# Hybrid decoder layer: weights cast straight into the ring, down projection by tokens, attention placed beside the FFN

## What was changed

- The weights come in one tensor in which each unit stands as it will lie in the ring. There is no cast to scratch ahead of the tiles: in the first tiles (number t from 0) GpSimd's queue casts each unit straight from f32 in DRAM into its ring slot. A third of the units is stored to scratch by SyncE in tile 1, a third in tile 2, a third in tile 3 (the second to the fourth tile); from the tile behind that on a unit is loaded from scratch.
- The down projection has the hidden activations as weights and the down weights as moving data, so the result stands by tokens. It goes in two halves of 512 channels; the first is copied to SBUF (`y2s`), the second stays in PSUM. The transposes `y2` are gone, and the norm adds two sums of squares.
- Attention has memory of its own (`rA`), so that it can run beside the delta rule and the FFN; more waits name single buffers instead of the end of a stage. The residual tile `xh` has one buffer instead of two.
- All places are new, with `PERIOD` 274.2 instead of 296.2, and tiles 0 and 1 have places of their own (`HEAD_OF`, left out here, as most of `PLACES_OF`).

```diff
+DW_FC = (8, 8, 6)
...
-PERIOD = 296.2
+PERIOD = 274.200
...
-at.3.3@5=-175.59 at.2.6@0=-173.41 at.2.7@7=-164.76 at.3.4@6=-164.51 at.3.5@2=-164 at.3.6@3=-162.17 at.3.7@1=-160.27 dn.0.0.0=-158.34 dn.1.0.0=-158.03
...
-dn.2.12.0=-9.93 dn.3.11.0=-6.97 dn.2.13.0=-6.72 dn.3.12.0=-3.97 dn.2.14.0=-3.47 dn.3.13.0=-0.51 dn.2.15.0=-0.26 ma.0@67=0 dn.3.14.0=2.62 dn.2.16.0=3.12
...
+at.3.4@6=-56.493 at.2.7@5=-55.121 at.3.5@5=-52.061 dn.1.17.0=-48.877 dn.0.22.0=-46.843 dn.1.18.0=-46.402 dn.2.0.0=-44.496 dn.1.19.0=-39.296 dn.2.1.0=-38.104
+at.3.6@3=-34.055 dn.2.2.0=-31.955 at.3.7@2=-30.630 dn.1.22.0=-30.500 dn.3.0.0=-29.045 dn.2.4.0=-23.709 dn.3.1.0=-20.988 dn.2.5.0=-16.869 dn.3.2.0=-12.334
+dn.2.6.0=-8.468 dn.3.4.0=-8.260 dn.2.7.0=-7.244 dn.3.5.0=-6.974 dn.3.6.0=-6.217 dn.2.8.0=0.059 dn.3.7.0=1.154 dn.3.8.0=4.230 dn.2.9.0=4.619 ma.0@61=6.833
...
+def _how(u):
+
+    t, n = u
+    kept = 1 + NAMES.index(n) % 3
+    return "cast" if t < kept else "keep" if t == kept else "load"
...
+def _add_transfers():
+
+    sp, pool = {}, AT["POOL"]
+    for u in UNITS:
+        i = UNIT_NO[u]
+        free = USES[UNITS[i - NSLOT]][1] + 1.0 if i >= NSLOT else -2e6
+        how = _how(u)
+        if how == "load":
+            sp["ld", *u] = free + 1e-4 * i
+        else:
+            pool["ld", *u] = (free if i >= NSLOT else -1e6 + 1 + 0.01 * i) + 1e-4 * i
+            if how == "keep":
+                sp["st", *u] = USES[u][0] + 1e-4 * i
+    po = AT["POOL"]
+    for t in range(NTILES):
+        for b in range(NB):
+            if t:
+                sp["xn", t, b] = AT["ACT"]["xA", t, b] - 12.0
+            sp["xl", t, b] = po["po", "p2", t - 1, b] + 9.0 if t else -1e6 + 20
+            sp["out", t, b] = po["po", "p2", t, b] + 3.0
+    AT["SP"] = sp
+
+
+_add_transfers()
...
-        xh = [v3(sb(f"xh{i}", NB * D), NB, D) for i in range(2)]
+        xh = v3(sb("xh", NB * D), NB, D)
...
-        sc = [v3(at_byte(rN, 2048 * i, 512, F32), 2, 256) for i in range(2)]
+        sc = [v3(at_byte(rA, 2048 * i, 512, F32), 2, 256) for i in range(2)]
-        y2T = v3(at_byte(rF, 0, 4096, F32), KC, T)
+        y2s = v3(at_byte(rF, 0, 2048, F32), NB, 512)
...
-            def dw(t, oc, hf):
-                n = t * 8 + oc
-                w.wait_ge(*unit_in(t, f"dn{oc // 2}{hf}"))
-                wd = v3(slot(t, f"dn{oc // 2}{hf}"), 11, 256)
-                if hf == 0:
-                    p = take(BANK["dw", t, oc, 0], (V_yd if oc % 2 else A_yd).at("y", t * 4 + oc // 2))
-                else:
-                    p = ps[BANK["dw", t, oc, 0]]
-                for f in range(11):
-                    fc = 11 * hf + f
+            def dw(t, hf, c, b):
+                w.wait_ge(*unit_in(t, f"dn{hf}{c}"))
+                wd = v3(slot(t, f"dn{hf}{c}"), DW_FC[c], 512)
+                if c == 0:
+                    freed = (A_sq.at("q", SQ_NO["p2", t, b]), V_po.at("y", PO_NO["p2", t, b])) if hf else (V_y0.at("c", t * NB + b),)
+                    take(BANK["dw", t, hf, 0, b], *freed)
+                p = ps[BANK["dw", t, hf, 0, b]]
+                for f in range(DW_FC[c]):
+                    fc = 8 * c + f
                     w.wait_ge(*G_hid.at("h", t * NPAIR + fc))
-                    i = mm(out=p, lhsT=wd[:, f, (oc % 2) * 128:(oc % 2) * 128 + 128], rhs=hidT[:, fc, :], start=fc == 0, stop=fc == NPAIR - 1)
-                i.then_inc(*P_dw.up("ab"[hf]))
-
-            def y2(t, b):
-                p = take2(BANK["y2", t, b], V_po.at("y", PO_NO["p2", t, b]))
-                w.wait_ge(*A_yd.at("y", t * 4 + 3))
-                w.wait_ge(*V_yd.at("y", t * 4 + 3))
-                for oc in range(8):
-                    i = pe.transpose(out=p[:, blk(oc)], in_=y2T[:, oc, blk(b)], identity=ident)
-                i.then_inc(*P_y2.up("t"))
+                    i = mm(out=p, lhsT=hidT[:, fc, blk(b)], rhs=wd[:, f, :], start=fc == 0, stop=fc == NPAIR - 1)
+                i.then_inc(*P_dw.up(f"{hf}{c}{b}"))
 
...
-            def post(kind, t, b):
-                n = PO_NO[kind, t, b]
+            def square(kind, t, b):
+                k = SQ_NO[kind, t, b]
                 if kind == "pw":
                     w.wait_ge(*P_wo.at("h1", t * NB + b))
+                    src, total = ps2(BANK["wo", t, b]), pw_ss[:, b:b + 1]
                 else:
-                    w.wait_ge(*P_y2.at("t", t * NB + b))
-                k = SQ_NO[kind, t, b]
-                if k:
-                    w.wait_ge(*A_sq.at("q", k - 1))
-                if n > 1:
-                    w.wait_ge(*V_pv.at("v", n - 2))
-                fn(out=jk, in_=ps2(BANK["wo" if kind == "pw" else "y2", t, b]), func=AF.Square, accum_out=po_ss[n % 2][:, :]).then_inc(*A_sq.up("q"))
+                    hf = int(kind == "p2")
+                    if hf:
+                        w.wait_ge(*P_dw.at(f"12{b}", t))
+                    else:
+                        w.wait_ge(*V_y0.at("c", t * NB + b))
+                    src, total = ps[BANK["dw", t, 1, 0, b]] if hf else y2s[:, b, :], p2_ss[:, hf, b:b + 1]
+                if t:
+                    w.wait_ge(*V_pv.at("v", PO_NO["pw" if kind == "pw" else "p2", t - 1, b]))
+                w.wait_ge(*A_sq.at("q", k - 1))
+                fn(out=jk[:, 0:src.shape[-1]], in_=src, func=AF.Square, accum_out=total).then_inc(*A_sq.up("q"))
 
             def up(t, pr, two):
                 n = t * NPAIR + pr
...
-            def dw(t, oc, hf):
-                if hf and oc % 2:
-                    w.wait_ge(*P_dw.at("b", t * 8 + oc))
-                    cp(out=y2T[:, oc, :], in_=ps[BANK["dw", t, oc, 0]]).then_inc(*V_yd.up("y"))
+            def dw(t, b):
+                w.wait_ge(*P_dw.at(f"02{b}", t))
+                cp(out=y2s[:, b, :], in_=ps[BANK["dw", t, 0, 0, b]]).then_inc(*V_y0.up("c"))
...
-                stt(out=yt[n % 2], in0=ps2(BANK["wo" if kind == "pw" else "y2", t, b]), scalar=r[:, 0:1], in1=(g2w if kind == "p2" else g1w)[:, :],
-                    op0=ALU.mult, op1=ALU.mult).then_inc(*V_po.up("y"))
+                if kind == "pw":
+                    i = stt(out=yt[n % 2], in0=ps2(BANK["wo", t, b]), scalar=r[:, 0:1], in1=g1w[:, :], op0=ALU.mult, op1=ALU.mult)
+                else:
+                    w.wait_ge(*V_y0.at("c", t * NB + b))
+                    stt(out=yt[n % 2][:, 0:512], in0=y2s[:, b, :], scalar=r[:, 0:1], in1=g2w[:, 0:512], op0=ALU.mult, op1=ALU.mult)
+                    i = stt(out=yt[n % 2][:, 512:1024], in0=ps[BANK["dw", t, 1, 0, b]], scalar=r[:, 0:1], in1=g2w[:, 512:1024], op0=ALU.mult, op1=ALU.mult)
+                i.then_inc(*V_po.up("y"))
...
-            def cast(names_):
-
-                for n in names_:
-                    for f, src in unit_src[n]:
-                        pool.dma_start(out=f(wsc[n]), in_=src).then_inc(d_cast[cast_of[n]], 16)
+            def ld(t, n):
+                u = UNIT_NO[t, n]
+                if u >= NSLOT:
+                    w.wait_ge(*unit_done(u - NSLOT))
+                    if UNITS[u - NSLOT][1] == "kvg":
+                        w.wait_ge(*P_k.at("k", UNITS[u - NSLOT][0]))
+                    if u - NSLOT in kept:
+                        w.wait_ge(*unit_kept(u - NSLOT))
+                pool.dma_start(out=wring[u % NSLOT][:, 0:UNIT_LEN[n]], in_=unit_src(n)).then_inc(d_wc[u % NSLOT], 16)
...
             def xl(t, b):
-                if t >= 2:
-                    w.wait_ge(d_o[b], 16 * (t - 1))
-                sp.dma_start(out=xh[t % 2][:, b, :], in_=xrow(x, t, b)).then_inc(d_x[t % 2][b], 16)
+                if t:
+                    w.wait_ge(d_o[b], 16 * t)
+                sp.dma_start(out=xh[:, b, :], in_=xrow(x, t, b)).then_inc(d_x[b], 16)
 
             def out_(t, b):
                 w.wait_ge(*G_po.at("x", PO_NO["p2", t, b]))
-                sp.dma_start(out=xrow(out, t, b), in_=xh[t % 2][:, b, :]).then_inc(d_o[b], 16)
+                sp.dma_start(out=xrow(out, t, b), in_=xh[:, b, :]).then_inc(d_o[b], 16)
...
-            def load(upto):
-                while nxt[0] < min(upto, len(UNITS)):
-                    u = nxt[0]
-                    n = UNITS[u][1]
-                    if u >= NSLOT:
-                        w.wait_ge(*unit_done(u - NSLOT))
-                    w.wait_ge(d_cast[cast_of[n]], cast_n[cast_of[n]])
-                    sp.dma_start(out=wring[u % NSLOT][:, 0:unit_len[n]], in_=wsc[n]).then_inc(d_w[u % NSLOT], 16)
-                    nxt[0] += 1
+            def ld(t, n):
+                u = UNIT_NO[t, n]
+                w.wait_ge(*unit_done(u - NSLOT))
+                if UNITS[u - NSLOT][1] == "kvg":
+                    w.wait_ge(*P_k.at("k", UNITS[u - NSLOT][0]))
+                if u - NSLOT in kept:
+                    w.wait_ge(*unit_kept(u - NSLOT))
+                w.wait_ge(*unit_kept(kept_of[n]))
+                sp.dma_start(out=wring[u % NSLOT][:, 0:UNIT_LEN[n]], in_=wsc[n]).then_inc(d_w[u % NSLOT], 16)
+
+            def keep(t, n):
+                w.wait_ge(*unit_in(t, n))
```

(142 more changed lines are left out.)

717 lines of the change are left out of this document (405 added, 312 removed), and 5 rows, old and new, of the table KINDS.

## The computation

```python
D_MODEL, BATCH, SEQ = 1024, 16, 2048
ATTN_Q_HEADS, ATTN_KV_HEADS, ATTN_HEAD_DIM, WINDOW = 8, 2, 64, 128
DN_HEADS, DN_HEAD_DIM, DN_CONV = 4, 128, 4
D_FF, FFN_CONV = 2816, 3
...
def hybrid_mixer(h, w_in, dn_conv_w, dn_a_log, dn_dt_bias, dn_norm_w, attn_sinks, rel_bias, w_attn_branch, w_dn_branch, w_out):
    b, s, _ = h.shape
    proj = h @ w_in
    splits = np.cumsum(IN_SPLIT_SIZES)[:-1].tolist()
    aq, ak, av, dqkv, dz, dbeta, da, gate_a, gate_d = jnp.split(proj, splits, axis=-1)
    y_attn = sliding_window_gqa(...)          # window 128, relative bias, a sink per head
    y_dn = gated_deltanet(...)                # causal conv, L2 norm, delta rule, gated RMS norm
    merged = jax.nn.sigmoid(gate_a) * (y_attn @ w_attn_branch) + jax.nn.sigmoid(gate_d) * (y_dn @ w_dn_branch)
    return merged @ w_out


def conv_ffn(h, w_up, conv_w, w_down):
    u = causal_depthwise_conv(h @ w_up, conv_w)
    gate, val = jnp.split(u, 2, axis=-1)
    return (jax.nn.gelu(gate, approximate=True) * val) @ w_down


def reference(x, c, ...):
    mod = silu(c) @ ada_w[l] + ada_b[l]
    sh1, sc1, g1, sh2, sc2, g2 = [m[:, None, :] for m in jnp.split(mod, N_MOD, axis=-1)]
    u = rms_norm(h, norm_mix_pre[l]) * (1.0 + sc1) + sh1
    y = hybrid_mixer(u, ...)
    h = h + g1 * rms_norm(y, norm_mix_post[l])
    u = rms_norm(h, norm_ffn_pre[l]) * (1.0 + sc2) + sh2
    y = conv_ffn(u, ffn_w_up[l], ffn_conv_w[l], ffn_w_down[l])
    h = h + g2 * rms_norm(y, norm_ffn_post[l])
```

## Where the time went without the edit

| | |
|---|---|
| measured times | 2698.11, 2949.2 and 2695.84 us; median 2698.11 us |
| profiled execution, span of its slowest core | 2695.4 us |
| TensorE busy | 2276.1 us (84%) |
| VectorE, ScalarE, GpSimd busy | 1663.1 (62%), 1452.6 (54%), 1273.9 us (47%) |
| transfers by hardware queue | 304.13 MB, 34.3% of the 16 engines' span |
| transfers by software queue (the casts) | 44.06 MB, 15.5% of it |

### Profiler output for the unedited kernel

The page is one execution under the profiler, slowest core; times in us unless marked ns, Lnnn a source line. Parts: engine busy times, 40 slices in busy tenths (PEclk is TensorE's granted clock), DMA queues, the critical chain, the costliest instruction groups (busy, mean ns, idle before and its releaser), DMA issues.

```text
span 2695.4 us, 48579 instructions; the slowest of 8 cores (2692.0 to 2695.4 us)
## 1 busy us (share of the span) xinstructions
PE 2276.1 (84%) x14394; PEld 1251.1 (46%) x14394; DVE 1663.1 (62%) x2942; ACT 1452.6 (54%) x3175; POOL 1273.9 (47%) x1225
## 2 busy tenths in 40 slices
PE   3545597999969997999979997999969997999697
...
PEclk8767798999989998999979998899989999899899
DMA  9999999735413362235413362225513362224242
GB/s 132 163 149 159 154 192 176 145 108 170 157 56 124 116 207 95 95 112 177 150 64 124 118 198 95 95 94 171 175 48 132 106 207 106 79 97 147 94 140 87
DMA packets 133096, 351.29 MB, mean 130 GB/s; under 512 B 17731, under 2 KB 84460, under 8 KB 114412
## 3 DMA queue, kind: packets, MB, share of 16 engines
q1 hardware_dynamic: 56908, 304.13, 34.3%
q0 software_dynamic: 75936, 44.06, 15.5%
...
## 4 chain that ended last, share of the span: by engine, by line
PE 67%; DVE 13%; issue 7%; ACT 4%; POOL 4%; DMA 2%; another core or an unknown queue 2%; DVEq 1%; POOLq 0%; ACTq 0%; SPq 0%
PE ps L919 33%; PE ps L1172 10%; PE ps L1148 3%; DVE rN L1609 2%; DVE nm L1613 2%; PE ps L959 2%; PE ps L1121 2%; PE ps L1135 2%; DMA rH<-ada_w 2%; PE ps L909 1%; PE ps L1067 1%; PE ps L901 1%; PE ps L1071 1%; PE ps L1057 1%
## 5 line engine op out<-in xcount | busy, mean ns | idle before, releaser
L919 PE MATMUL ps<-uT,wr 128*128 128x512 bf16 x4928 | 1136.8, 382 | 39.6 <-DVE rF L1754 12.5
L919 PEld LDWEIGHTS ps<-uT,wr 128*128 128x128 bf16 x4928 | 473.0, 98 | 569.3 <-issue 62.6
L1172 PE MATMUL ps<-rH,wr 128*128 128x512 bf16 x1408 | 322.0, 381 | 21.8 <-POOL rH L1959 21.8
L1967 POOL TENSOR_TENSOR rF<-rF 128x511 f32<-128x511 f32 x176 | 223.4, 1270 | 159.5 <-DVE rF L1757 143.0
L1576 DVE SCALAR_TENSOR_TENSOR rN<-ps,vec,rN 128x509 f32<-128x509 f32 (+2 forms) x288 | 212.6, 747 | 61.2 <-ACT hdn L1295 41.1
L1959 POOL TENSOR_TENSOR rH<-rF 128x512 bf16<-128x512 f32 x176 | 223.3, 1271 | 56.4 <-ACT rF L1428 41.0
L1172 PEld LDWEIGHTS ps<-rH,wr 128*128 128x128 bf16 x1408 | 135.2, 98 | 174.7 <-issue 28.6
L1870 POOL TENSOR_TENSOR rN<-dqk 128x512 bf16<-128x512 bf16 x64 | 65.7, 1038 | 272.4 <-ACT dqk L1299 211.8
L1953 POOL TENSOR_TENSOR xh<-xh,rH 128x1024 f32<-128x1024 f32 x64 | 150.5, 2353 | 61.2 <-DVE rH L1741 50.4
L1946 POOL TENSOR_TENSOR por<-por,half 128x1 f32<-128x1 f32 x64 | 35.2, 553 | 297.5 <-DVE por L1732 297.4
L1749 DVE SCALAR_TENSOR_TENSOR rF<-ps,vec,rF 128x511 f32<-128x511 f32 x176 | 131.0, 744 | 67.3 <-ACT hff L1415 67.0
...
## 6 DMA issues: line engine op xcount, KB each, us to landing
...
```

Of the source, the lines that this page charges most:

```text
L919: i = mm(out=p, lhsT=wu[:, kc, c0:c0 + 128], rhs=uT[t % 2][:, kc, :], start=kc == 0, stop=kc == KC - 1)
L1172: i = mm(out=p, lhsT=wd[:, f, (oc % 2) * 128:(oc % 2) * 128 + 128], rhs=hidT[:, fc, :], start=fc == 0, stop=fc == NPAIR - 1)
L1967: tt(out=acc, in0=acc, in1=fft[pr % 2][:, 1:T], op=ALU.add).then_inc(*G_up.up("v"))
```

## Expected

From tile 2 on, matmuls were taken as the limit except in a thin attention stretch, and the beginning as limited by transfers. 2698 - 154 (seven tile steps) - 20 (start) = 2524 us; likeliest 2525, range 2455 to 2600.

## Measured

Run time went down by 3.6%.

The changed kernel took 2598.49 us (median; 2595.61 to 2604.25) against 2696.98 us before in the same measurement: a ratio of 0.9637, 95% interval 0.9623 to 0.9652, so 3.6% faster. Some executions of every kernel are some per cent longer, with a lower clock on one die; the ratios and intervals leave them out, the medians do not. The profiled execution has a span of 2594.1 us on its slowest core. The forecast was 2525 us with a range of 2455 to 2600: the time lies in the range, 1.5 us from its end, and the gain was 98.5 us where 173 were forecast.

A forecast was written before the change was run, and what follows sets the result against it.

The forecast's parts named there:

- Attention beside the FFN: Next tile's attention, run before its delta rule, keeps TensorE busy only 20.3 of 40 us at clock 0.65; it moves over the FFN.
- The transposes: Down projection: its 176 matmuls per tile stay, and only the 4.2 us of transposes into token order go.
- 22 us per tile: Gain taken per tile step from attention over the FFN and dropped transposes, with some idle time staying.
- up to 27 of 40 us of the thin stretch: Attention stretch before the next tile's delta rule: 20.3 us busy are 13 us at full clock, so up to 27 can go.
- Seven equal steps: Seven tile steps each gain the same 22 us, giving 154 us.
- stalls behind the casts: GpSimd stalls behind its own loads, counted as +10 us against the earlier start.
- The start: Transfer-limited beginning: without the way through scratch it is 30 us earlier, less 10 us of stalls, so 20 us won.
- The rate of casts: Casts from contiguous rows write about 165 MB per ms against 106 before, so a full pass takes 190 us.
- The way to the other side: Casts stay at the old rate, three passes take 890 us, GpSimd blocks: about 2720 us; slower given 0.04.

## Review

### Why the prediction was right, and where its terms missed

The forecast was 2525 us (2455 to 2600), from 154 us won in seven tile steps by laying attention over the FFN and dropping the transposes, and 20 us won at the start. Measured were 2598.5 us, ratio 0.9637 (0.9623 to 0.9652). In the traces the seven steps gave 47 us and the start 56 us, with 2 us lost behind the last down projection. Both effects of the forecast were there, but their sizes were wrong in opposite ways: the seven steps gave 107 us less than forecast and the start 36 us more. That the time still lies in the range, by 1.5 us, is luck.

**The main cause.** Two things made the gain. First, the start: the first down projection ended at 579 instead of 635 us, 56 us won. Second, the steady tiles: 288 to 292 us instead of 300 to 306 for tiles 3 to 6 (numbers from 0; a tile is counted from the end of one down projection to the next), 55 us won. Tiles 1, 2 and 7 and what stands behind them gave 10 us back; the spans differ by 101 us.

**Attention beside the FFN: right in kind.** The forecast said that the next tile's attention leaves TensorE thinly used ahead of the FFN, and would fit beside it. In tile 4 of the kernel before, the stretch from the output projection to the FFN has TensorE busy for 30.8 of 51 us at a clock of 0.74; in the changed kernel it is busy for 29.4 of 41 us at 0.79, the attention transposes wait 2.6 instead of 9.1 us, and the FFN stretch runs at 1.00 instead of 0.96. With the second half of the attention of tiles 3 to 7 put ahead of the FFN of the tile before each, the five steps took 105.8 us more, and the kernel 2707 us, as long as before (ratio 1.0002). So the placing is worth at least the steady gain in this order of steps. It is not shown to be all of it, since that run packs the attention closer than the kernel before did. In tile 4 TensorE's busy time fell by 6.7 us (4.2 the transposes, 2.6 the output projection at a higher clock) and its idle time by 7.3; waits of the attention transposes fell by 6.5 us, the wait of the down projection for the hidden activations by 3.0, and others grew. The wait of the down projection may have gone with its new form or with the finer waits; that was not tried apart. Full clock is the level of 2.4 GHz; a figure such as 0.79 or 0.74 mixes it with the level of 1.2 GHz. It stood at 0.74 where TensorE was busy for 30.8 of 51 us, at 0.79 for 29.4 of 41, and at 1.00 in the FFN stretch, busy for 146.9 of 152. The Trainium skill, TensorE: Matmul & The Clock Gate, "What's actually happening", says that a gate passes part of the clock's pulses by how busy the array has been. These stretches agree.

**The transposes: right.** The forecast let their 4.2 us per tile count in full. Adding 32 of the same size per tile (4.1 us) made the span 31 us longer, against 33 us of work; the ratios say 22, give or take 19.

**22 us per tile: too much.** This is the term that failed. Tiles 3 to 6 gained 13.6, 13.8, 15.7 and 12.3 us. The forecast let up to 27 of 40 us of the thin stretch go, as if attention alone stood in it. It lost 10 us, from 51 to 41. In it the output projection, two norms and the residual lead to the FFN, one after the other, and the new order leaves the first half of the attention there, with VectorE busy for 32.8 of 41 us. So 11.6 us in it are still idle. The forecast also took 296 us for a tile, the period written in the code; the trace has 300 to 306, mean 303.7 for tiles 1 to 6.

**Seven equal steps: wrong.** The last step has no next tile whose attention could fill it, and it went from 216 to 220 us: 26 us of the missing 107. TensorE is idle for 27 us in it before and for 30 after, though the transposes are gone; why it grew stays open. Tile 1 went from 306.5 to 313.4 and tile 2 from 300.6 to 297.9 us, which is 48 us of it; 33 us come from tiles 3 to 6. With every unit cast and stored in tile 0, tiles 1 and 2 were 11 and 6 us shorter, so the repeated casts and the stores in these tiles explain 17 of the 48 us. The forecast had 10 us for stalls behind the casts. In tile 1 TensorE waits for units being cast at two places, 2.9 and 2.6 us; it waits for none in tile 4. What makes the rest of these two tiles' shortfall stays open; their places, which are their own, were not tried apart.

**The start: right in direction, too small.** The forecast counted 30 us for it less 10 us for stalls. It is not the new order of steps alone that shortened it: with that order and the casts sent through scratch again, all at once or spread, the first down projection ended at 810 or 759 us, because loads of x waited up to 132 or 74 us behind the casts. So with this order, casting straight into the ring is what makes the start short. The contiguous source is a part: with rows of 1 KB the start took 603 instead of 579 us and the kernel 2636 us (ratio 0.9732 against 0.9637). How the 56 us against the old order split further stays open, since the old order with direct casts was not tried.

**The rate of casts: right.** The estimate was 165 MB written per ms for contiguous rows; the trace has 169, and 123 with rows of 1 KB. Casts to scratch stayed at 124 to 125 even from contiguous rows. At 169 MB written, 338 MB per ms are read, counted in the time that the engines spent on the casts. The Trainium skill, DMA: Bandwidth & Descriptors, "Specifications", puts the limit of one core's share of HBM at about 358 GB/s. The trace is just below it; no run here shows that this limit is what held the casts.

**The way to the other side: it did not come.** The forecast gave 2720 us for casts that stay at the old rate of about 106 MB per ms in all three passes. With the casts slowed to 123 the kernel lost about 26 us by the ratios and stayed 2.7% faster than before (ratio 0.9732). The rate of 106 itself was not reached, so 2720 us is not refuted, but this run makes it look priced too high.
